# The weight stream of a hybrid block on 8 cores: 1 MB units stored as four 2 KB-row blocks instead of two 4 KB-row blocks

### What is the reference?

```python
xn = rms_norm(h_res, attn_norm_w[l])
proj = jnp.einsum('bsd,de->bse', xn, w_in[l])      # q, k, v, gate_b, gate_c, hc
...
q = rope(rms_norm(q, q_norm_w[l]), cos, sin)
k = rope(rms_norm(k, k_norm_w[l]), cos, sin)
attn = diff_attention(q, k, v, lam)                # 8 heads, block-causal mask
attn = rms_norm(attn, subln_w[l], SUBLN_EPS) * (1.0 - lam_init)
conv = gate_b * causal_depthwise_conv(gate_c * hc, conv_w[l])
mixed = jnp.concatenate([attn.astype(conv.dtype), conv], axis=-1)
h_res = h_res + jnp.einsum('bse,ed->bsd', mixed, w_out[l])
fn = rms_norm(h_res, ffn_norm_w[l])
g = jnp.einsum('bsd,df->bsf', fn, w_gate[l])
u = jnp.einsum('bsd,df->bsf', fn, w_up[l])
h_res = h_res + jnp.einsum('bsf,fd->bsd', jax.nn.silu(g) * u, w_down[l])
```

### Which lines change?

The host stores each unit as four blocks of 128 rows of 2 KB instead of two blocks of 128 rows of 4 KB, one block per k tile. One transfer still brings a unit, now with four runs of 2 KB per partition instead of two of 4 KB. The pieces of the first and last units are of the same sizes as before, each now a whole block or two of them (the two 512 KB pieces change from one 4 KB run per partition to two of 2 KB). The tiles in SBUF, the order and all waits are the same.

```diff
                 if name == LAST:
                     for kk in range(UK):
-                        c, part = slice(kk * NB, (kk + 1) * NB), slice(kk % 2 * NB, (kk % 2 + 1) * NB)
-                        sp.dma_start(dst[:, c], src[kk // 2][:, part]).then_inc(s_last[kk], 16)
-                else:
-                    sp.dma_start(dst.rearrange("p (g c) -> p g c", g=2), src.rearrange("g p c -> p g c")).then_inc(s_raw[n], 16)
+                        c = slice(kk * NB, (kk + 1) * NB)
+                        sp.dma_start(dst[:, c], src[kk]).then_inc(s_last[kk], 16)
+                else:
+                    sp.dma_start(dst.rearrange("p (g c) -> p g c", g=UK), src.rearrange("g p c -> p g c")).then_inc(s_raw[n], 16)
...
             for kk in range(2):
                 c = slice(kk * NB, (kk + 1) * NB)
-                sp.dma_start(t0[:, c], x0[0][:, c]).then_inc(s_first[2 * kk], 16)
-                sp.dma_start(k0[:, c], w0[0][:, c]).then_inc(s_first[2 * kk + 1], 16)
-            sp.dma_start(t0[:, 2 * SEQ:4 * SEQ], x0[1]).then_inc(s_first[4], 16)
-            sp.dma_start(k0[:, 2 * NB:4 * NB], w0[1]).then_inc(s_first[5], 16)
+                sp.dma_start(t0[:, c], x0[kk]).then_inc(s_first[2 * kk], 16)
+                sp.dma_start(k0[:, c], w0[kk]).then_inc(s_first[2 * kk + 1], 16)
+            rest = slice(2 * NB, 4 * NB)
+            sp.dma_start(t0[:, rest].rearrange("p (g c) -> p g c", g=2), x0[2:4].rearrange("g p c -> p g c")).then_inc(s_first[4], 16)
+            sp.dma_start(k0[:, rest].rearrange("p (g c) -> p g c", g=2), w0[2:4].rearrange("g p c -> p g c")).then_inc(s_first[5], 16)
...
-def in_halves(a):
-
-    a = a.reshape(a.shape[:-1] + (2, a.shape[-1] // 2))
+def in_parts(a):
+
+    a = a.reshape(a.shape[:-1] + (UK, a.shape[-1] // UK))
     return np.ascontiguousarray(np.moveaxis(a, -2, -3))
```

More of the change, by code:

```diff
@@ L1519, in blocked @@
     w = w.reshape(r // (tiles * P), tiles, P, c // columns, columns)
-    return in_halves(w.transpose(3, 0, 2, 1, 4).reshape(c // columns, r // (tiles * P), P, tiles * columns))
-def in_halves(a):
-    a = a.reshape(a.shape[:-1] + (2, a.shape[-1] // 2))
+    return in_parts(w.transpose(3, 0, 2, 1, 4).reshape(c // columns, r // (tiles * P), P, tiles * columns))
+def in_parts(a):
+    a = a.reshape(a.shape[:-1] + (UK, a.shape[-1] // UK))
     return np.ascontiguousarray(np.moveaxis(a, -2, -3))
@@ L1554 @@
                                  np.tile(lam[None], (P, 1))], axis=1)
-        maps.append({"x_turned": in_halves(turned), "x_rows": in_halves(by_rows), **shared, "pack_a": np.ascontiguousarray(pack_a),
+        maps.append({"x_turned": in_parts(turned), "x_rows": in_parts(by_rows), **shared, "pack_a": np.ascontiguousarray(pack_a),
                      "pack_b": np.ascontiguousarray(pack_b), "mask_row": key_mask(order, core)[None, :]})
```

### Where does the old version spend its time?

The page is one execution under the profiler, slowest core; times in us unless marked ns, Lnnn a source line. Parts: engine busy times, 40 slices in busy tenths (PEclk is TensorE's granted clock), DMA queues, the critical chain, the costliest instruction groups (busy, mean ns, idle before and its releaser), DMA issues.

```text
span 673.3 us, 7469 instructions; the slowest of 8 cores (667.3 to 673.3 us)
## 1 busy us (share of the span) xinstructions
PE 559.0 (83%) x2606; PEld 249.4 (37%) x2606; DVE 155.5 (23%) x268; ACT 130.4 (19%) x230; POOL 22.1 (3%) x31
## 2 busy tenths in 40 slices
PE   4999979999999999799999999776666665665765
PEld 3775347842337667333333233221211211211211
DVE  4697426363622101210111110101001000000000
ACT  5672223322223212221111111101001000000000
POOL 0101000020202000000000000000000000000000
PEclk9999999999999999888888888889999999999998
DMA  7999999799999997899999999999999999999995
GB/s 240 298 334 312 343 334 324 249 292 332 344 326 329 347 331 253 274 340 340 317 341 345 322 345 321 332 347 325 334 344 323 339 346 325 343 336 325 335 336 194
DMA packets 56900, 215.77 MB, mean 320 GB/s; under 512 B 3488, under 2 KB 3616, under 8 KB 56864
## 3 DMA queue, kind: packets, MB, share of 16 engines
q1 hardware_dynamic: 56720, 215.23, 96.1%
q10 hardware_dynamic: 144, 0.07, 0.0%
HBM read 214.76 MB, written 0.52 MB: 320 GB/s over the span
## 4 chain that ended last, share of the span: by engine, by line
PE 40%; DMA 40%; SPq 14%; DVE 2%; issue 2%; ACT 1%; POOL 0%; DVEq 0%; ACTq 0%; POOLq 0%
DMA w_raw<-in_w_down 22%; PE bank L1341 16%; SPq L517 13%; PE bank L1163 10%; DMA w_raw<-in_w_up 10%; DMA w_raw<-in_w_in 6%; DMA w_raw<-in_w_gate 3%; PE bank L1415 2%; PE bank L1430 2%; PE bank L1416 2%; PE bank L1417 2%; PE bank L1368 2%; PE bank L1246 1%; PE bank L1307 1%; POOL rot_a L567 0%
## 5 line engine op out<-in xcount | busy, mean ns | idle before, releaser
L1341 PE MATMUL bank<-w_raw,fn 128*64 128x512 f32 x704 | 184.5, 672 | 35.4 <-DMA w_raw<-in_w_up 19.6
L1341 PE MATMUL bank<-w_raw,hid 128*64 128x512 f32 x344 | 86.1, 621 | 50.2 <-DMA w_raw<-in_w_down 50.2
L1341 PEld LDWEIGHTS bank<-w_raw,fn 128*64 128x64 f32 x704 | 55.1, 150 | 154.8 <-issue 154.3
L642 ACT ACTIVATE bottom<-bank 64x512 f32<-64x512 f32 x37 | 22.0, 593 | 310.7 <-PE bank L1341 291.0
L1341 PEld LDWEIGHTS bank<-w_raw,hid 128*64 128x64 f32 x344 | 25.9, 140 | 109.6 <-issue 109.6
L1341 PE MATMUL bank<-w_raw,own 128*64 128x512 f32 x256 | 60.9, 603 | 2.5 <-DMA w_raw<-in_w_in 2.5
L1163 PE MATMUL bank<-wh,xh 128*128 128x512 f32 x128 | 50.9, 406 | 12.2 <-ACT wh L609 11.3
L1163 PE MATMUL bank<-w_lo,xh 128*128 128x512 f32 x128 | 49.6, 396 | 0.0
L1163 PE MATMUL bank<-wh,w_lo 128*128 128x512 f32 x128 | 48.9, 390 | 0.0
L1341 PE MATMUL bank<-w_raw,mix 128*64 128x512 f32 x128 | 33.4, 669 | 1.1 <-DVE mix L1117 1.1
L1163 PEld LDWEIGHTS bank<-wh,xh 128*128 128x128 f32 x128 | 24.4, 192 | 19.7 <-issue 14.7
(11 more groups left out here) (154 smaller groups left out, 389.7 us busy)
## 6 DMA issues: line engine op xcount, KB each, us to landing
w_raw<-in_w_gate SPq DMA_DIRECT2D x44, 1024.0 KB, 21.8
w_raw<-in_w_up SPq DMA_DIRECT2D x44, 1024.0 KB, 21.8
w_raw<-in_w_down SPq DMA_DIRECT2D x43, 1024.0 KB, 12.6
w_raw<-in_w_in SPq DMA_DIRECT2D x39, 1024.0 KB, 22.3
w_raw<-in_w_out SPq DMA_DIRECT2D x16, 1024.0 KB, 16.0
w_raw<-in_w_v SPq DMA_DIRECT2D x8, 1024.0 KB, 21.1
w_raw<-in_x_rows SPq DMA_DIRECT2D x4, 1024.0 KB, 18.5
w_raw<-in_x_turned SPq DMA_DIRECT2D x3, 1024.0 KB, 20.7
```

What stands on the lines that cost most here:

```text
L642: act.activation(bottom[:, n % 2, :], bank[OWN:P, BANK[b], :], ACT.Copy).then_inc(s_bottom, 1)
L1341: ins = pe.matmul(bank[rows, BANK[b], :], operand[:, skip + k, 0:OWN], w[:, kk * NB:(kk + 1) * NB], start=k < 2 and (first if k == 0 else ...
```

### What were the times without the change?

| what | value |
|---|---|
| time, median of 2 runs | 682.69 us (674.88 and 690.5) |
| the profiled execution: time | 674.88 us |
| the profiled execution: span of the slowest core | 673.3 us (all cores: 667.3 to 673.3) |
| TensorE busy | 559.0 us, 83% of the span |
| VectorE, ScalarE, GpSimd busy | 155.5, 130.4, 22.1 us |
| DMA | 215.77 MB, 320 GB/s over the span |
| DMA packets | 56,900, of them 56,864 under 8 KB, 3,616 under 2 KB |

### What happened to the run time?

Slower: a run takes 4.1% more time than it did.

The kernel with four 2 KB blocks per unit takes 706.28 us (median of 13 executions, 700.74 to 731.94); the kernel before, timed beside it, 691.18 us (12 executions, 674.26 to 693.32). The ratio is 1.041, with a 95% interval of 1.032 to 1.049: slower by 4%. The ratio leaves out slow executions of both kernels (one half of the chip behind the other, or over 1.5% above the kernel's fastest) and compares nine of 700.74 to 710.82 us with three of the kernel before, of 674.26, 674.88 and 681.31 us (its other nine took 690.5 to 693.32), so it is not the quotient of the two medians. The forecast was 678 us in a range of 666 to 697.

A forecast was written before the change was run, and what follows sets the result against it. The prediction took the input stream's rate, apparently set by memory behind the DMA engines, as the bound. It added 0 for bytes and perhaps 1 ns per added packet, 3 us, to the profiled 674.9 us: 678 us, range 666 to 697.

The forecast's parts named there:

- what bounds the kernel: Input stream, most of the run: engines at 1.00 from 420 to 600 us with 335 and 339 GB/s; only its rate counts.
- The count: Data packets doubled in 204 units, 256 to 512 each: about 52,000 more, or 3,300 more on each engine.
- issuing: Queue of the stream: an estimated 1.3 us for 512 packets still fits in the 3.1 us of a unit.
- the slack: Steady stream at 337 GB/s: a 2 KB packet may take 97 ns before it slows, so most packet cost is hidden.
- The term: Added packets on each engine: perhaps 1 ns per added packet, 3 us in the sum.
- memory as the ceiling: Steady stream: engines can hand over small packets faster than it asks, so the bound looks to be the memory behind them.
- the rates at the ends: First and last pieces before the change: 407, 356, 380 and 372 GB/s, read as 86 to 92 ns per 2 KB packet.
- The rival: Small packets cost what the stream cannot hide: 5 ns on each of 3,300, 17 us, 694 us; slower by over 2%, 0.22.

### Why was the prediction wrong?

**The main cause.** Every packet costs its DMA engine 9 ns beside its bytes, and the engines are the bound, busy without a pause for most of the run. The change adds 3,232 packets to each engine; 3,232 x 9 ns is 29 us, and cores 0 to 3 took 27.7 us longer (median 697.6 against 669.9). That the two agree so closely is in part chance: by their packets' durations the engines of these cores were busy 31 us longer (the waits grew a little as well) and idle for 18 us instead of 22. With 8 KB, 4 KB, 2 KB and 1 KB packets the packet that did not wait took 309, 159, 84 and 46 ns, one straight line with 9 ns at zero bytes, and the steady stretches of core 0 ran at 339, 335 to 339, 320 and 280 to 288 GB/s. With 1 KB packets the kernel took 773.35 us, in one execution, where the kernel before took 684.67 us on that chip: 88.7 us for 9,760 packets more per engine, again 9 ns each.

**Right: what bounds the kernel.** The forecast said that the input stream bounds most of the run, that only its rate counts, and that the bytes and the order stay. The profile after has the same megabytes, a DMA share of 1.00 in the steady stretches and TensorE idle for a third of them. The count was right too: "3,300 more on each engine", measured 3,232.

**Right: issuing.** The forecast let 512 packets per unit be issued in time. Between 540 and 640 us half of the issues took no more than 0.45 us and the rate was the same 320 GB/s as where the issuing queue looked busy, from 420 to 520 us on core 0. Its longer instructions are engines that are full. The size was off: an issue was put at 1.3 us, and the shortest took 0.367 us.

**Wrong: the slack.** The step that failed is this one: a 2 KB packet "may take 97 ns before the stream slows", stretches at both ends show 86 to 92 ns, so "most of a packet's own cost is hidden", and 1 ns per added packet was put into the sum. The term was mis-sized by nine times, 3 us instead of 29. The forecast treated the 194 ns that a 4 KB packet takes on average as a pace set from outside, into which a packet of 159 ns plus anything up to 35 ns would fit. The single packets show something else: three out of four take exactly 159 ns, and the average comes from those that wait; one packet in a hundred takes over 700 ns. An engine that works at full pace between waits has no slack: whatever is added to each packet is added to the sum. The waits go with the bytes, 9 to 10 ns per KB with packets of 8, 4, 2 and 1 KB stored in whole blocks (12 with the 2 KB packets in strips), and do not shrink when there are more packets to pay for.

**Wrong: memory as the ceiling.** The forecast named the memory as the bound behind the engines. When the gate and up tiles were read from SBUF instead, from one standing area over and over, 4 KB packets ran at 397 GB/s and 2 KB packets at 378.5: the memory costs about a sixth of the rate, but the 2 KB packets lost about the same, 8 ns each, without it. And 8 KB packets took the kernel to 0.986 of the time before (0.980 to 0.992), past a ceiling that should have held it. That gain, 8 to 10 us, is less than the 14.5 us of 1,608 packets fewer per engine at 9 ns; longer waits (78 ns a packet against twice 36) and engines idle for part of the first 300 us can have taken the rest, and which of them did stays open. The Trainium skill (HBM Reference, Specifications (TRN2)) gives each core of a pair about 358 GB/s when both stream; read as a cap that absorbs a packet's overhead it would have made this change free. No steady stretch fed from memory reached that number here, the best was 341 GB/s, and the loss came without it.

**Wrong: the rates at the ends.** The forecast took four windows at the start and the end of the kernel before, at 407, 356, 380 and 372 GB/s, as what 2 KB packets can do, 86 to 92 ns each. Three of the four moved mostly 4 KB packets (79%, 99% and 75% of the bytes); only the last, at 372 GB/s, was a stretch of 2 KB packets. The range was wrong as well, since 407 GB/s would be 81 ns. Even so 86 ns was near the true 84 ns of a 2 KB packet that does not wait: the packets of these windows waited little (2 KB packets took 84 to 88 ns on average there). The mistake that counts was to compare it with 97 ns, which already has the waits in it. The right comparison is twice 84 with 159.

**The rival was the truth, too small.** The forecast's other case named the mechanism, a packet cost that the stream cannot hide, with 5 ns and 694 us. At 9 ns it gives 29 us and about 704 us; the kernel took 706.28 us, outside the range of 666 to 697.

**Not the storage.** With the four 2 KB runs of each partition set in one strip of memory instead of in blocks 256 KB apart, the ratio to the kernel before was 1.042, against 1.041 for the change. How the blocks lie costs nothing that these runs can see; the number of packets accounts for the loss.

The Trainium skill (DMA: Bandwidth & Descriptors, Specifications) puts the least transfer for line rate at 512 bytes. The measurement decides otherwise for a stream that fills the engines: at 2 KB it loses 4.5% of its rate against 4 KB (320 against 335 GB/s), at 1 KB about 15% (280 to 288). The same page (Why small descriptors are slow) names a fixed overhead per packet inside the engine of about 3 cycles and says that transfers between SBUF and SBUF do not suffer from small packets. The traces agree with a fixed overhead, measure it at 9 ns, and find 8 ns of it between SBUF and SBUF as well.

### What carries over to other kernels?

Where the DMA engines are the bound, count packets as well as bytes: the time of an engine is its packets times 9 ns plus its bytes at 27.3 GB/s plus the waits for memory, and the three add. That holds for the packets of 1 to 8 KB measured here, and with 8 KB the kernel gained less than the 9 ns alone would give. Read the median of single packets, not the average rate, to see whether an engine has slack; a DMA share of 1.00 with most packets at the duration of a packet that does not wait has none. Read their sizes too, before a rate is taken for that of one size. Store a unit so that each partition's part is one contiguous run as long as the destination allows, and let a finer layout pay 9 ns per added packet only if something waits for it.

### What did the runs show of the hardware that was not expected?

- The semaphore's 4-byte packet takes 9 ns, and so does the fixed part of every data packet from 1 KB to 8 KB. Packets of 512 bytes took 27 ns, on the same line.
- Waits for memory come to few packets and are long: in the kernel before 15% of the 4 KB packets took over 1.2 times the median, and one in a hundred took over 700 ns; with 2 KB packets 7.5% did, and one in a hundred took over 556 ns.
- Eight cores streaming from memory lose 36 ns per 4 KB packet to it on average; with SBUF as the source a 4 KB packet took 165 ns instead of 195, by the rate.
- The time from issue to landing fell with more packets per unit, from 21.8 to 17.0 us for the up tiles (median, core 0), while the stream was slower. An estimate from the rates: at 3.1 and 3.3 us a unit, about seven and five units were under way. The time tells how many units stand in the queue, not how fast they move.
